# The up projections of a feed-forward network in pairs of column groups, with a seven-product scheme for two of eight row pairs

**Profiler page.** One profiled execution on the slowest core, in us unless ns is written; L12 is line 12 of the kernel. 1 busy time (PEld: TensorE's weight loads), 2 busy tenths in 40 slices (PEclk: granted clock), 3 DMA queues, 4 the chain that ended last, 5 costly groups with the idle time before them and its releaser, 6 DMA issues.

```text
span 2253.0 us, 27618 instructions
## 1 busy us (share of the span) xinstructions
PE 2236.8 (99%) x10052; PEld 1842.2 (82%) x10052; DVE 1168.0 (52%) x1224; ACT 1041.8 (46%) x1261; POOL 41.0 (2%) x71
## 2 busy tenths in 40 slices
PE   8999999999999999999999999999999999999998
PEld 6888888888888888877777888888888888888886
DVE  5555444454555444445655665545454454445555
ACT  6454433444444444454444544545443344444454
POOL 1000000000000000010010000000000000000000
PEclk9999999999999999999999999999999999999999
DMA  8666666666666666665555555656666666666654
GB/s 284 187 191 189 187 193 192 195 187 189 191 187 188 197 195 192 181 176 168 174 172 160 186 187 183 191 187 187 189 192 190 193 193 190 187 188 210 187 191 143
DMA packets 311679, 425.31 MB, mean 189 GB/s; under 512 B 18969, under 2 KB 195105, under 8 KB 311345
## 3 DMA queue, kind: packets, MB, share of 16 engines
q1 hardware_dynamic: 309840, 419.24, 60.6%
q0 software_dynamic: 1472, 4.70, 0.8%
q10 hardware_dynamic: 288, 0.30, 0.0%
HBM read 422.06 MB, written 2.11 MB: 188 GB/s over the span
## 4 chain that ended last, share of the span: by engine, by line
PE 98%; DMA 1%; ACT 0%; issue 0%; DVE 0%; ACTq 0%; POOLq 0%; POOL 0%; SPq 0%
PE acc L1256 31%; PE acc L1258 31%; PE acc L1257 31%; PE turn L1276 1%; DMA raw<-in_ffn_first 0%; PE turn L1496 0%; PE turn L1509 0%; DMA raw<-in_ffn_w_up 0%; DMA gains<-in_all_gains 0%; DVE w_lo L846 0%; PE fox L1449 0%; PE fox L1459 0%; PE fox L1470 0%; ACT w_hi L429 0%; PE fox L1258 0%
## 5 line engine op out<-in xcount | busy, mean ns | idle before, releaser
L846 DVE TENSOR_TENSOR w_lo<-raw,w_hi 128x1024 fp32r<-128x1024 f32 x787 | 970.2, 1234 | 1039.3 <-ACT w_hi L429 1038.4
L429 ACT ACTIVATE w_hi<-raw 128x1024 fp32r<-128x1024 f32 x787 | 834.0, 1060 | 1184.8 <-PE acc L1258 1170.1
L1256 PE MATMUL acc<-w_hi,x_hi 128*128 128x512 f32 x1580 | 621.9, 394 | 3.3 <-DVE w_lo L846 2.0
L1258 PE MATMUL acc<-w_hi,x_lo 128*128 128x512 f32 x1580 | 615.8, 390 | 0.0
L1257 PE MATMUL acc<-w_lo,x_hi 128*128 128x512 f32 x1580 | 615.2, 389 | 0.0
L1256 PEld LDWEIGHTS acc<-w_hi,x_hi 128*128 128x128 f32 x1580 | 296.6, 188 | 70.8 <-issue 5.7
L1258 PEld LDWEIGHTS acc<-w_hi,x_lo 128*128 128x128 f32 x1580 | 296.5, 188 | 62.8
L1257 PEld LDWEIGHTS acc<-w_lo,x_hi 128*128 128x128 f32 x1580 | 296.8, 188 | 59.7
L1256 PE MATMUL acc<-w_hi,slab_r 128*128 128x512 f32 x832 | 325.2, 391 | 0.0
L1258 PE MATMUL acc<-w_hi,slab_r 128*128 128x512 f32 x832 | 323.9, 389 | 0.0
L1257 PE MATMUL acc<-w_lo,slab_r 128*128 128x512 f32 x832 | 323.7, 389 | 0.0
(11 more groups left out here) (205 smaller groups left out, 667.5 us busy)
## 6 DMA issues: line engine op xcount, KB each, us to landing
raw<-in_ffn_w_down SPq DMA_DIRECT2D x176, 512.0 KB
raw<-in_ffn_w_gate SPq DMA_DIRECT2D x344, 256.0 KB
raw<-in_ffn_w_up SPq DMA_DIRECT2D x344, 256.0 KB
raw<-in_w_in SPq DMA_DIRECT2D x96, 512.0 KB
raw<-in_w_merge_gate SPq DMA_DIRECT2D x64, 512.0 KB
raw<-in_w_out SPq DMA_DIRECT2D x32, 512.0 KB
raw<-in_w_ple_gate SPq DMA_DIRECT2D x32, 512.0 KB
raw<-in_w_branch_fox SPq DMA_DIRECT2D x16, 512.0 KB
```

Of the source, the lines that this page charges most:

```text
L429: nc.scalar.activation(w_hi[:, slot, :, :], raw[:, slot, :, :], ACT.Copy).then_inc(hi_split, 1)
L846: nc.vector.tensor_tensor(w_lo[:, slot, :, :], raw[:, slot, :, :], w_hi[:, slot, :, :].bitcast(F32), ALU.subtract).then_inc(lo_split, 1)
L1256: nc.tensor.matmul(to, hi(kt)[:, tok], w_hi[:, slot, k, :], start=kt == 0, stop=False)
L1258: last = nc.tensor.matmul(to, lo(kt)[:, tok], w_hi[:, slot, k, :], start=False, stop=kt == BK * nb - 1)
```

**Old kernel.**

- device time, median of 3 runs: 2254.73 us (2254.68 to 2255.59)
- profiled execution: 2254.82 us, span 2253.0 us
- PE (TensorE) busy: 2236.8 us, 99%, 10052 matmuls
- DVE (VectorE) busy: 1168.0 us, 52%
- ACT (ScalarE) busy: 1041.8 us, 46%
- chain that ended last: PE 98%, DMA 1%
- DMA: 425.31 MB, mean 189 GB/s
- granted TensorE clock, mean: 0.999
- silu on ACT, 128x256: 463 ns of one
- silu product on DVE, 128x256: 477 ns of one

**Reference program.**

```python
SEQ, D_MODEL, D_FF = 256, 2048, 5632                   # float32 throughout
def swiglu(x, w_gate, w_up, w_down):
    return (jax.nn.silu(x @ w_gate) * (x @ w_up)) @ w_down

h = h + 0.5 * swiglu(rms_norm(h, ffn1_norm), ffn1_w_gate, ffn1_w_up, ffn1_w_down)
# projection, two attentions, merge: unchanged
h = h + merged @ w_out
h = h + 0.5 * swiglu(rms_norm(h, ffn2_norm), ffn2_w_gate, ffn2_w_up, ffn2_w_down)
...
```

**Modification.** The four up phases go by pairs of groups, each pair on four banks; pairs alternate between the `acc` banks and the other four. One load, one high split and one low split now handle an item of four weight tiles (2048 elements of a partition, 1 MB); three such slots rotate, the third in memory that is idle in that phase (for the second network that memory is `x_hi` and `x_lo`). The weights are stored so that an item is contiguous for each partition. For two of the eight row pairs (units 0 and 1), the 2x2 product of token halves and column groups is made with seven products (each still of three matmuls) in place of eight, in 17 of the 22 pairs. Four products (item A) are done late in the stage before, then ScalarE copies two of the banks and VectorE adds them to the others, and the pair's own stage begins with the remaining three (item B). VectorE makes the four weight sums (`make_steps`) and, once a phase that needs them, the token sums (`make_sums`). Loops are unrolled.

```diff
+FIRST_BLOCKS = 16
+UNITS = KD // BK
+US = 2
+QUADS = 3
+DOWN_OF = {"up1a": "down1a", "up1b": "down1b", "up2a": "down2a", "up2b": "down2b"}
+BEFORE = {"up1a": "up1a", "up1b": "down1a", "up2a": "up2a", "up2b": "down2a"}
+
+Item = namedtuple("Item", "kind pair unit at quad quad_free raw raw_free raw_count trio_free trio_count step")
+
+
+def stage_of(pair, first, pairs):
+
+    own = [("S", pair, u) for u in range(UNITS)]
+    if pair > first:
+        own = [("B", pair, 0), own[US], ("B", pair, 1), *own[US + 1:]]
+    if pair + 1 < pairs:
+        later = [("A", pair + 1, u) for u in range(US)]
+        own = [*own[:-3], later[0], own[-3], later[1], *own[-2:]]
+    return own
+
+
+def up_items(name):
+
...
+def item_tables(block):
+
+    counts, steps, stages, after = {"raw": [0] * QUADS, "trio": [0] * US}, 0, {}, {}
+    for name, (pairs, first) in UPS.items():
+        b0 = block[name] + (FIRST_BLOCKS if name == "up1a" else 0)
+        early = block[BEFORE[name]]
+        quad_free, raw_free, trio_free = [b0 - 2, b0, early], [b0 - 2, b0, early], [early] * US
+        order, quad, slot, at, made = ((0, 1, 2) if name == "up2a" else (2, 0, 1)), 0, 0, b0, []
+        for p in range(first, pairs):
+            stage = []
+            for kind, pair, u in stage_of(p, first, pairs):
+                q = order[quad % QUADS]
+                quad += 1
+                raw, r_free, r_count, t_free, t_count, step = None, 0, 0, 0, 0, 0
+                if kind != "B":
+                    raw = order[slot % QUADS]
+                    slot += 1
+                    counts["raw"][raw] += 1
+                    r_free, r_count = raw_free[raw], counts["raw"][raw]
+                    raw_free[raw] = at + 1
+                if kind == "A":
+                    steps += 1
+                    counts["trio"][u] += 1
+                    t_free, t_count, step = trio_free[u], counts["trio"][u], steps
+                if kind == "B":
+                    trio_free[u] = at + 1
+                stage.append(Item(kind, pair, u, at, q, quad_free[q], raw, r_free, r_count, t_free, t_count, step))
+                quad_free[q] = at + 1
+                at += 1
+            made.append(stage)
+        stages[name] = made
+        after[block[DOWN_OF[name]]] = (raw_free, quad_free)
+    return stages, after
+
+
...
+        def more(name):
+            return (more1, more1_r) if name in ("up1a", "up1b") else (more2, more2_r)
+
+        def raw_quad(name, q):
+            return raw_tiles[:, 4 * q:4 * q + 4, :] if q < 2 else more(name)[0][:, 0:4, :]
...
+        x_banks, y_banks = acc, [*turn_bank, *fox_bank]
+
+        def banks_of(name, pair):
+            return x_banks if (pair + UPS[name][0]) % 2 == 0 else y_banks
+
...
+            def feed_forward(up, w_up, first_pair, w_down, kt0, kts):
+                down = DOWN_OF[up]
+                if up == "up1a":
+                    sp.dma_start(raw[:, 0, 0, :], w_up[0, 0, :, 0, :]).then_inc(first_raw, 16)
+                    sp.dma_start(raw[:, 0, 1, :], w_up[0, 0, :, 2, :]).then_inc(raw_full[0], 32)
...
+                if up == "up2a":
+                    sp.wait_ge(multiplied, BLOCK[up])
+                for stage in STAGES[up]:
+                    for it in stage:
+                        source = w_up[first_pair + it.pair, it.unit]
+                        if it.kind != "B" and it.raw_free > 0:
+                            sp.wait_ge(lo_split, it.raw_free)
+                        if it.kind == "S":
+                            sp.dma_start(raw_quad(up, it.raw), source).then_inc(quad_full[it.raw], 16)
+                        if it.kind == "A":
+                            sp.dma_start(raw_quad(up, it.raw)[:, 0:3:2, :], source[:, 0:2, :]).then_inc(quad_full[it.raw], 16)
+                            sp.wait_ge(lo_split, it.trio_free)
+                            sp.dma_start(trio(up, it.unit)[:, 0:2, :], source[:, 2:4, :]).then_inc(trio_full[it.unit], 16)
                 b = BLOCK[down]
                 for c in range(4):
...
+            def silu(after, name, pair):
+
+                act.wait_ge(multiplied, after)
+                banks = banks_of(name, pair)
+                if TURN[name] + 2 * pair > TURNS["x"]:
+                    act.wait_ge(turned, TURN[name] + 2 * pair - TURNS["x"])
+                for ct in range(2):
+                    for t in range(TT):
+                        last = nc.scalar.activation(scratch[:, t, ct * TOK:(ct + 1) * TOK], banks[2 * ct + t][:, 0:TOK], ACT.Silu,
+                                                    scale=rstd[:, t:t + 1])
+                    last.then_inc(silu_done, 1)
+
+            def split_item(name, it):
+
+                n = 3 if it.kind == "B" else 4
+                of = trio(name, it.unit) if it.kind == "B" else raw_quad(name, it.raw)
+                if it.kind == "S":
+                    act.wait_ge(quad_full[it.raw], 16 * it.raw_count)
+                if it.kind == "A":
+                    act.wait_ge(steps_made, it.step)
+                act.wait_ge(multiplied, it.quad_free)
+                nc.scalar.activation(hi_quad(name, it.quad)[:, 0:n, :], of[:, 0:n, :], ACT.Copy)\
+                    .then_inc(hi_split, item_counts(name, it))
+
+            def copy_parts(name, pair):
+
+                a = next(it for it in STAGES[name][pair - 1 - UPS[name][1]] if it.kind == "A" and it.unit == US - 1)
+                act.wait_ge(multiplied, a.at + 1)
+                banks = banks_of(name, pair)
+                if PAIRS[name, pair] > 1:
+                    act.wait_ge(combined, PAIRS[name, pair] - 1)
+                nc.scalar.activation(m1_copy, banks[0][:, :], ACT.Copy)
+                nc.scalar.activation(m5_copy, banks[2][:, :], ACT.Copy).then_inc(parts_copied, 1)
...
+            def up_phase(name, sums=None, rows=None):
+
+                pairs, first = UPS[name]
+                for n, stage in enumerate(STAGES[name]):
+                    pair = first + n
+                    for k, it in enumerate(stage):
+                        split_item(name, it)
+                        if k == 1 and pair > 0:
+                            if name in ("up1a", "up2a") and pair == 1:
+                                act.wait_ge(rstd_done, 1 if name == "up1a" else 3)
+                            silu(stage[0].at, name, pair - 1)
+                        if k == 1 and n == 0 and rows:
+                            rows()
+                        if k == 3 and n == 0 and sums is not None:
+                            split_sums(sums)
+                        if k == 4 and pair > 0:
+                            turn_hidden(name, pair - 1)
+                    if pair + 1 < pairs:
+                        copy_parts(name, pair + 1)
+
...
+            def hidden_out(name, pair):
+
+                banks = banks_of(name, pair)
+                for ct in range(2):
+                    silus[0] += 1
+                    dve.wait_ge(silu_done, silus[0])
+                    for t in range(TT):
+                        part = scratch[:, t, ct * TOK:(ct + 1) * TOK]
+                        last = nc.vector.scalar_tensor_tensor(out=part, in0=banks[2 * ct + t][:, TOK:], scalar=rstd[:, t:t + 1],
+                                                              in1=part, op0=ALU.mult, op1=ALU.mult)
+                    last.then_inc(read_out, 1)
...
+            def split_item(name, it):
+
+                n = 3 if it.kind == "B" else 4
+                of = trio(name, it.unit) if it.kind == "B" else raw_quad(name, it.raw)
+                dve.wait_ge(hi_split, it.at + 1)
+                nc.vector.tensor_tensor(lo_quad(name, it.quad)[:, 0:n, :], of[:, 0:n, :],
+                                        hi_quad(name, it.quad)[:, 0:n, :].bitcast(F32), ALU.subtract)\
+                    .then_inc(lo_split, item_counts(name, it))
+
+            def make_steps(name, it):
+
+                dve.wait_ge(quad_full[it.raw], 16 * it.raw_count)
+                dve.wait_ge(trio_full[it.unit], 16 * it.trio_count)
+                q, b = raw_quad(name, it.raw), trio(name, it.unit)
+                after_own(nc.vector.tensor_tensor(q[:, 1, :], q[:, 2, :], q[:, 0, :], ALU.subtract))
+                nc.vector.tensor_tensor(q[:, 2, :], b[:, 1, :], q[:, 2, :], ALU.subtract)
+                after_own(nc.vector.tensor_tensor(q[:, 3, :], b[:, 1, :], q[:, 1, :], ALU.subtract))
+                nc.vector.tensor_tensor(b[:, 2, :], b[:, 0, :], q[:, 3, :], ALU.subtract).then_inc(steps_made, 1)
+
+            def combine(name, pair):
+
+                dve.wait_ge(parts_copied, PAIRS[name, pair])
+                c11, c21, c12, c22 = banks_of(name, pair)
+                u2 = spare(name)
+                after_own(nc.vector.tensor_tensor(u2, c22[:, :], m1_copy, ALU.add))
+                nc.vector.tensor_tensor(c12[:, :], c12[:, :], u2, ALU.add)
+                after_own(nc.vector.tensor_tensor(c21[:, :], c21[:, :], u2, ALU.add))
```

(182 more changed lines are left out.)

211 lines of the change are left out of this document (95 added, 116 removed).

**Estimate beforehand.** TensorE was taken to bound the up phases, busy 100 of 100 us at full clock. Sum: 2254.7 - 23.2 + 10 + 4 + 2 + 20 - 1 = 2266.5 us; predicted 2266 us, range 2242 to 2287.

**Effect.** New time over old: 0.9976, so close to no change.

The kernel after takes 2250.41 us (median of 15 runs, 2249.06 to 2252.95) against 2255.59 us before (15 runs): ratio 0.9976, 95% interval 0.9969 to 0.9984. It is 0.24% faster; 102 matmuls fewer alone would be 1.03%.

What follows compares the result with a forecast made beforehand.

Steps and rivals of the forecast that it cites:

- The gain: Up phases: 6 of 192 matmuls go from 17 pairs, 102 x 0.227 = 23.2 us saved, all on the path.
- The start of up2a: Up2a's loads wait until TensorE has ended the phase before; load and splits then leave TensorE idle 10 us.
- The token sums: Ahead of up2a's third item TensorE idles some 4 us more while VectorE makes the token sums.
- the first block of down2a: Down2a's first block waits for the slot of up2a's last item: 2 us.
- The start of the kernel: The first pairs may start about 1 us earlier, a gain of 1 us.
- the chain within each stage: In 13 stages with B and A items, S5's low split ends up to 2.4 us late: 31 us, counted as 20.
- The side that the prediction called unlikely: Second A load lands within 3 us, chains fit under matmuls, 14 us remain: about 2245 us; chance of faster 0.26.

**Why the prediction was wrong.**

The forecast was 2266 us with 62% for slower; the kernel takes 2250.41 us against 2255.59 (0.9976) and is faster. The seven-product scheme saves 23.2 us, and the main cause that only 5 us of them are left is the start of the second network's first up phase (up2a), which takes back 12 us; waits behind the token sums, at the same phase's S5 and at the next down phase take another 6.8. The prediction had that start nearly right; what made its sum too large was a cost of 20 us within the stages that did not arise. Its terms, one by one:

- **The gain was right.** 102 matmuls at 0.227 us are 23.2 us, and they are gone from TensorE's path in full. With the seven-product scheme alone taken out, two stages take 88.9 us instead of 86.1 to 86.3.
- **The start of up2a was right in kind and 2 us too small.** The forecast had 10 us in which TensorE idles because no load may start before the phase `out` ends; 9.1 us were measured. It put nothing on what follows: at a granted clock of 0.50, which is the level of 1.2 GHz, 15 matmuls came at 0.43 us instead of 0.23, 3.0 us more. With the wait moved to the third load and nothing else changed, the kernel took 2237.54 us, 12.0 us less (9.1 + 3.0 = 12.1), and the mean granted clock of its trace was 0.999 instead of 0.995. The Trainium skill ("TensorE: Matmul & The Clock Gate", Part 1: The HAM clock gate) says that the clock is throttled by default and that activity releases it; the trace agrees, 0.50 behind the idle stretch and 1.00 from 1415 us on.
- **The token sums and the first block of down2a (the down phase behind up2a) were about right.** Forecast 4 and 2 us. TensorE waits 3.0 us before up2a's third item, while VectorE makes the sums, and 1.2 us before S5 of that stage (not one of the 13 below; VectorE comes late there, behind the sums and two loads for A items); and 2.6 us at down2a, because the last of up2a's 58 items lies in the slot that down2a's first block needs. With another slot order alone this last wait went, and the kernel took 2246.13 us, 3.6 us less. That the 3.0 and the 1.2 us are the price of the token sums is read from the trace; both are gone in the kernel without the scheme, and no run took out the sums alone.
- **The start of the kernel:** 1 us forecast, about 1.5 measured.
- **The step that failed was the chain within each stage,** counted at 20 us (up to 2.4 us in each of 13 stages). In these 13 stages it cost nothing. A stage is the work on one pair of column groups; TensorE begins it with the pair's B items, S4 and S5 are its ordinary items of units 4 and 5, and the A items belong to the next pair. The forecast had S5's low part ready 2.4 us too late. Forecast and measured end of each link, us after the stage's start, in a stage of the first up phase:

| link | forecast | kernel after |
|---|---|---|
| silus (and table loads), B split may begin | 4.5 | 1.6 |
| B item's low split | 8 | 4.9 |
| next low split | 10.4 | 7.3 |
| steps (weight sums) of the first A item | 13.3 | 9.9 |
| S4's low split | 15.6 | 12.1 |
| load of the second A item landed | 21.2 | 17.5 |
| its steps | 24.1 | 20.2 |
| S5's low split | 26.4 | 22.4 |
| TensorE wants S5 | 24.0 | 24.0 |

The first link makes 2.9 us of the 4.0 us at the end. Of these, 2.6 us are two table loads of 1.28 us that the chain had at every pair and the kernel doesn't have; the rest is silus counted a little too long. The other 1.1 us are small surpluses: the load 0.2 us, the steps and splits the remainder. The rows of the kernel before already said so: in a window of 230 us with ten groups they count only four table loads at the silu's line. Over its whole trace there are ten for 44 groups: one at about every second group in the first up phase of each network, none in the other two up phases. In the unrolled code ScalarE changes tables by the silus twice in the whole kernel. Why the loop of the kernel before loads a table in some phases and not in others was not tested.

The chain itself was sound, and its place 1.6 us away from costing. With an exponential of one element before and another behind the silus, which brings both table loads back, the kernel took 2278.72 us, 28 us over the change; S5's low split ended 25.3 us after the stage's start, TensorE waited at S5, and a stage took about 1.7 us more. With the first exponential only, one of the loads fell behind the stage's start and the split ended at 24.0 us; the first up phase nearly kept its rhythm (two stages in 86.3 and 86.6 us against 86.3 and 86.1), and the kernel took 2261.95 us. There the loss arose elsewhere: of 15.9 us between the two traces 8.3 stand behind the last pairs of the four phases (1.6 to 2.2 us each), where both table loads lay on the path, and some 4 are matmuls at the lower clock behind waits.

The Trainium skill ("ScalarE: Activation LUTs", Table sets: the hidden batching unit) says that cheap functions such as copy are filler in every table set. The trace agrees: copies and silus alternate in the up phases of the first network from 60 to 590 us of the kernel after with no load between them.

With the chain at zero and the clock's 3 us added, the forecast sum would be 2254.7 - 23.2 + 10 + 3 + 4 + 2 - 1 = 2249.5 us. The side that the prediction called unlikely, in which each stage's chain fits under the matmuls, was the one that came, for another reason than it named (a faster load): the second A item's load landed 5.4 us after its slot was free, not within 3. That side's 2245 us left 14 us at up2a and down2a, though the prediction's own terms there add up to 10 + 4 + 2 = 16.

**What to carry to other kernels.**

Before a chain is charged with a table load, divide the count of loads by the count of the instructions that are said to need them: four loads for ten groups meant that most groups had none. When a change lends a busy phase's buffer to the next phase, let only the loads into that buffer wait; here two other slots stood free, and a single wait in front of all three took 12 of 23 us. Price an idle stretch of TensorE at its length and the slow matmuls that can come behind it.

**What the runs showed of the hardware.**

- A table load that stands ahead of a wait costs nothing: with an exponential of one element ahead of each pair's silus, the exponential's load of 1.28 us lay in 3.5 us of idle time, while the silu's load behind the wait moved the chain by 1.28 + 0.20 us. Behind the last pair of a phase ScalarE had no idle time, and both loads (from 274.17 us) lay ahead of transposes that came 2.2 us late.
- 9.1 us of idle TensorE brought the clock to 0.50 in the kernel after. Behind shorter waits the same place can go either way. The wait of 2.56 us at down2a was followed by matmuls at 0.23 us in the kernel after and by seven at 0.43 us in the kernel with that one exponential. The wait of 2.98 us before up2a's third item was followed by full speed in the kernel after, and with the other slot order by eight or so at 0.43 us that began 1.3 us behind it. Each slow matmul costs 0.2 us, so by an estimate from these rows such a wait can cost some 1.5 us beyond its length, or nothing.
- A load of 1 MB, stored so that the 8 KB of a partition are contiguous, landed in 4.8 to 4.9 us, with 364 GB/s in a window in which the compute engines were all but idle (DMA share 0.98). In an up phase 0.61 of the DMA time gave 189 GB/s before, which means 310 at full share; after, 0.56 gave 190 GB/s (1500 to 1550 us), which means about 340. Packets under 2 KB fell from 195105 to 11328. No run changed the layout alone.
